# Adding the locality mask in sixteen pieces during the second FFN

**Trace summary.** How to read it: one execution, slowest core, us unless ns; L and a number is a source line. 1 busy time by engine, 2 the same in 40 slices (tenths; PEclk the granted TensorE clock), 3 DMA queues, 4 the chain that set the end, 5 groups by cost and what they waited for, 6 DMA issues and landing times.

```text
span 1445.4 us, 20776 instructions
## 1 busy us (share of the span) xinstructions
PE 1424.5 (99%) x6864; PEld 1185.4 (82%) x6864; DVE 870.8 (60%) x1113; ACT 747.6 (52%) x1216; POOL 88.8 (6%) x101
## 2 busy tenths in 40 slices
PE   9999999999999999999999999999999999999999
PEld 7888888778888888888878988888888898888887
DVE  5555575766555565555685665555657756566654
ACT  6444464656444454444535654444545465465553
POOL 2100110010000000000250000000013000000000
PEclk9999999999999999999999999999999999999999
DMA  9877746325555646556453145556575513555551
GB/s 304 243 224 217 219 159 204 117 67 162 191 185 189 202 154 202 187 180 203 163 182 118 45 142 193 189 189 201 178 209 168 175 59 101 175 166 184 182 184 54
DMA packets 189938, 248.21 MB, mean 172 GB/s; under 512 B 15194, under 2 KB 128101, under 8 KB 189760
## 3 DMA queue, kind: packets, MB, share of 16 engines
q1 hardware_dynamic: 187904, 241.35, 52.6%
q0 software_dynamic: 1984, 6.21, 1.8%
HBM read 246.33 MB, written 1.17 MB: 171 GB/s over the span
## 4 chain that ended last, share of the span: by engine, by line
PE 92%; DVE 4%; issue 2%; ACT 1%; POOL 1%; DMA 0%; SPq 0%; ACTq 0%; DVEq 0%
PE ps L271 26%; PE ps L273 26%; PE ps L272 26%; PE ps L759 2%; PE ps L795 2%; PE ps L554 1%; PE ps L784 1%; DVE wlo L264 1%; PE ps L284 1%; DVE h L475 1%; PE ps L366 1%; PE ps L961 1%; PE ps L285 1%; PE ps L289 1%; PE ps L331 1%
## 5 line engine op out<-in xcount | busy, mean ns | idle before, releaser
L264 DVE TENSOR_TENSOR wlo<-raw,whi 128x1024 fp32r<-128x1024 f32 x450 | 561.8, 1258 | 384.6 <-ACT whi L256 384.5
L256 ACT CAST whi<-raw 128x1024 fp32r<-128x1024 f32 x450 | 470.0, 1051 | 366.6 <-PE ps L273 350.0
L271 PE MATMUL ps<-whi,xhi 128*128 128x512 f32 x1280 | 500.7, 391 | 3.3 <-DVE wlo L264 3.3
L272 PE MATMUL ps<-wlo,xhi 128*128 128x512 f32 x1280 | 498.7, 390 | 0.0
L273 PE MATMUL ps<-whi,xlo 128*128 128x512 f32 x1280 | 498.6, 390 | 0.0
L271 PEld LDWEIGHTS ps<-whi,xhi 128*128 128x128 f32 x1280 | 240.6, 188 | 53.2 <-DVE wlo L264 3.8
L273 PEld LDWEIGHTS ps<-whi,xlo 128*128 128x128 f32 x1280 | 240.7, 188 | 50.3
L272 PEld LDWEIGHTS ps<-wlo,xhi 128*128 128x128 f32 x1280 | 240.8, 188 | 49.6
L271 PE MATMUL ps<-whi,thi 128*128 128x512 f32 x400 | 160.5, 401 | 0.0
L273 PE MATMUL ps<-whi,tlo 128*128 128x512 f32 x400 | 156.5, 391 | 0.0
L272 PE MATMUL ps<-wlo,thi 128*128 128x512 f32 x400 | 156.0, 390 | 0.0
(11 more groups left out here) (181 smaller groups left out, 1139.2 us busy)
## 6 DMA issues: line engine op xcount, KB each, us to landing
raw<-in_ffn_wg_dram SPq DMA_DIRECT2D x176, 256.0 KB, 2.9
raw<-in_ffn_wu_dram SPq DMA_DIRECT2D x176, 256.0 KB, 3.0
raw<-in_ffn_wd_dram SPq DMA_DIRECT2D x176, 256.0 KB, 3.0
raw<-in_w_ffn_up_dram SPq DMA_DIRECT2D x88, 256.0 KB, 3.5
raw<-in_w_in_dram SPq DMA_DIRECT2D x80, 256.0 KB, 3.2
raw<-in_diff_w_in_dram SPq DMA_DIRECT2D x48, 256.0 KB, 3.0
raw<-in_na_w_in_dram SPq DMA_DIRECT2D x48, 256.0 KB, 3.2
raw<-in_w_ffn_down_dram SPq DMA_DIRECT2D x44, 256.0 KB, 3.1
```

The lines of the kernel that those rows point to most:

```text
L256: nc.scalar.copy(whi[:, s], raw[:, s]).then_inc(s_hi, 1)
L264: nc.vector.tensor_tensor(wlo[:, s], raw[:, s], whi[:, s].bitcast(F32), ALU.subtract).then_inc(s_lo, 1)
L271: nc.tensor.matmul(outs[t], ahi[:, c], whi[:, s, i], start=start, stop=False)
L272: nc.tensor.matmul(outs[t], ahi[:, c], wlo[:, s, i], start=False, stop=False)
```

**Old kernel.**

| | before |
|---|---|
| median of the timed runs | 1448.38 us |
| span of the profiled execution, first to last instruction | 1445.4 us |
| TensorE matmul busy | 1424.5 us (99%) |
| VectorE busy | 870.8 us (60%) |
| ScalarE busy | 747.6 us (52%) |
| GpSimd busy | 88.8 us (6%) |
| low part, line 264, 450 times | mean 1258 ns |
| mean granted TensorE clock | 0.999 |
| granted clock from 741 to 762 us | 0.92 |

**Task.**

```
def first_block(...):                       # two layers
    h = h + 0.5 * rmsnorm(swiglu(rmsnorm(h)))          # FFN 1 of the layer
    m = diff_attention(u) or neighborhood_attention(u)  # layer 0, layer 1
    h = h + rmsnorm(m)
    h = h + 0.5 * rmsnorm(swiglu(rmsnorm(h)))          # FFN 2 of the layer

def neighborhood_attention(h, w_in, w_out, rpb):        # 16 heads, grid of 4 x 64 tokens
    q, k, v = split(h @ w_in, 3)
    # each query sees 16 columns around its own, in all 4 grid rows
    sc = q . k_win * scale + rpb[:, dr, dc]
    return softmax(sc) @ v_win  @ w_out
second_block(...)   # gated attention with two branches, then an FFN with a convolution
```

**Change tried.** The two additions of 128 x 4096 elements become sixteen of 128 x 512. They stand ahead of the post-norm of the second FFN in GpSimd's program, and piece i waits until TensorE has used weight unit 3i of that FFN. VectorE waits for sixteen pieces instead of two before the neighborhood attention.

```diff
+NAP = 16
...
             post_pool(pool, steps, 1, 1.0)
             pre_pool(pool, steps, 2)
+            pool.wait_ge(s_nab, 16 * GR * GR)
+            pool.wait_ge(s_cst2, 16)
+            for i in range(NAP):
+                t, rows = i // (NAP // NT), NAH * GR * NT // NAP
+                pool.wait_ge(s_used, used(n["f1"] + 3 * i))
+                v = nab[:, t].rearrange("p h (r c) -> p (h r) c", r=GR)[:, rows * (i % (NAP // NT)):rows * (i % (NAP // NT) + 1)]
+                nc.gpsimd.tensor_tensor(v, v, win.unsqueeze(1).broadcast_to([P, rows, GW]), ALU.add).then_inc(s_nar, 1)
             post_pool(pool, steps, 2, 0.5)
             pre_pool(pool, steps, 3)
             post_pool(pool, steps, 3, 0.5)
             pre_pool(pool, steps, 4)
             zero_pool(pool, 1, 4)
-            pool.wait_ge(s_nab, 16 * GR * GR)
-            pool.wait_ge(s_cst2, 16)
-            for t in range(NT):
-                v = nab[:, t].rearrange("p h (r c) -> p (h r) c", r=GR)
-                nc.gpsimd.tensor_tensor(v, v, win.unsqueeze(1).broadcast_to([P, NAH * GR, GW]), ALU.add).then_inc(s_nar, 1)
             post_pool(pool, steps, 4, 1.0)
...
             between = qkv_dve(1, n["qkv1"], 4, False)
-            dve.wait_ge(s_nar, 2)
+            dve.wait_ge(s_nar, NAP)
             attn_dve(dve, steps, 1, "na", between)
```

**Outcome.** About level: a run takes 0.34% less time than it did.

The changed kernel takes 1442.12 us (median of five runs, 1441.89 to 1443.65) beside 1447.26 us for the kernel before on the same chip. The ratio is 0.9966, with a 95% interval of 0.9955 to 0.9977: 5.1 us less. The span of the profiled execution goes from 1445.4 to 1440.3 us, the same 5.1 us. Lines of the file are one higher than before, so the split (the low part) is line 265 now, and the transposes of the hidden state are line 555.

The account below looks back on a forecast made before the run. TensorE, busy for 99% of the span, was taken to bound the kernel. Removing the QKV-stage loss gave 1448.4 - 5.2 = 1443.2 us, with nothing added for the pieces; 1443.3 us was predicted, between 1442.2 and 1445.3.

Parts of the forecast that it names:

- The size of the loss: QKV stage of the neighborhood layer: 3.50 us extra before one matmul start plus eight matmuls taking 3.52 instead of 1.81, together 5.2 us.
- slow matmuls: QKV stage, 742.42 to 745.94 us: eight matmuls take 3.52 us instead of 1.81, granted clock 0.92, counted in the 5.2 us.
- TensorE would not give the loss back later: After the QKV stage: all 5.2 us lie on the path to the end, as TensorE has no later idle time.
- A piece was put at 1.2 us: Second FFN: sixteen additions of about 19.6 / 16 = 1.2 us each, one per three weight units.
- No wait of TensorE was expected from the pieces: Second FFN: the ring covers a split losing 1.2 us; pieces start a whole unit before the gating.
- The other side that was named: Second FFN: VectorE falls behind, each piece's 1.2 us reaches TensorE, 19.6 us added, 5.2 gone, 1462.8 us; slower: chance 0.04.
- VectorE makes almost no progress beside a large GpSimd addition: QKV stage: three splits average 6,357 ns against a mean of 1,258 beside 19.6 us of additions; the six-unit ring runs dry.
- The argument from the place: Second FFN: pieces start a whole unit before the gating, four units before the low half is needed, so no TensorE wait.

**Why the prediction was right, and what it took too broadly.**

The main cause of the gain is the length of one GpSimd instruction, not its place. Two additions of 128 x 4096 held VectorE's split (the subtraction that gives a weight unit's low part, with two operands in SBUF) so that one took up to 9.4 us instead of 1.2; the ring of six weight units ran out, TensorE waited 3.34 us and then ran eight matmuls at half pace: 5.2 us by the trace, of which 5.1 us show in the time. With the sixteen pieces back to back at the old place in the QKV stage the kernel took 1442.21 us, beside 1442.12 us for the changed kernel and 1447.1 to 1447.3 us for the kernel before. With two undivided additions in the FFN it took 1455.0 us.

- The size of the loss was read from TensorE's starts: 3.50 us of gap and 1.71 us of slow matmuls, 5.2 us together. Measured: 5.1 us. The gap alone, which the list of waits gives as 3.3 us, would have been a third too little. That the slow matmuls belong to the loss holds for most executions of the kernel before, not for all: of fifteen executions taken beside the experiments' kernels, two took 1445.5 us at a mean granted clock of 1.000, the rest 1446.95 us or more at 0.999 or less. Neither of the two was profiled, so that they lacked the slow matmuls is argued and not shown.
- That TensorE would not give the loss back later was right: taken one by one, its matmuls start 5.17 us earlier in the changed kernel at 750 us and 5.07 us earlier at the end. The reason given, that TensorE has no later idle time, was too strong: in the kernel before it is idle for 3.7 us between 762 and 1440 us, and only 0.1 us of the loss came back there.
- A piece was put at 1.2 us and takes 1.30. No wait of TensorE was expected from the pieces, and none came: VectorE was busy 2.7 us longer in the FFN, and the gating kept its 1.1 us before the transposes. The other side that was named, 19.6 us of pieces that all reach TensorE and 1462.8 us in all, did not come.
- Too broad was that VectorE makes almost no progress beside a large GpSimd addition. The splits do not, but an evacuation (VectorE's copy of an accumulator out of PSUM) took its usual 0.74 us while one ran. GpSimd's memsets, which read nothing, did not hold splits at all: two beside them took 1.18 us each.
- The argument from the place (pieces start a whole unit before the gating) described the change well but wasn't needed: back to back in the QKV stage, the same pieces cause no wait of TensorE either.
- The time was put at 1443.3 us and came to 1442.12. The gain was sized to 0.1 us; the rest is the baseline, 1448.38 us as the median of the first three runs and 1447.26 us with two more.

A step failed in an expectation after it. With four additions at the old place, 1442.1 to 1443 us was expected, and 1445.95 us measured. The splits were timed to 0.4 us and the ring covered all but 0.3 us of them, but the evacuation of an accumulator behind four delayed splits was left out; TensorE waited 2.06 us for it and then ran slowly for nine matmuls.

**What to carry to other kernels.**

A GpSimd instruction that reads SBUF beside VectorE instructions with two SBUF operands is best cut so that one piece plus one VectorE instruction is shorter than the time in which the bottleneck uses up one unit. Here a piece that waited for its split took 2.3 us against 2.72 us and was free; one of 5.6 us was not, and no run shows where between them it begins to cost. With the short pieces the place did not matter (1442.12 and 1442.21 us). With the undivided additions it did: they cost 5.1 us in the QKV stage, where the ring of weight units took up part of the delay, and 12.9 us in the FFN, where the gating stood behind the delayed split. Look also at what stands behind the delayed instruction in the engine's order, not only at the buffer that it fills.

**What the runs showed of the hardware.**

The two engines take turns: with sixteen additions of 128 x 512 back to back, each split got in after the piece that it met, and none lasted over 2.35 us. With four of 128 x 2048 the same held: a split got in between any two, after up to 5.64 us.

The slow matmuls after a wait did not follow the length of the wait. After waits of 3.34 us (before), 5.53 us (two additions in the FFN) and 2.06 us (four in the QKV stage) the matmuls started 0.43 us apart, half pace, at a granted clock of 0.50 (the 1.2 GHz level; 743 to 745, 417 to 422 and 748 to 750 us of the three traces). The slow matmuls cost 1.6 to 2.4 us each time. After the 2.89 us wait of the first undivided addition in the FFN they went on at 0.23 us and 1.00 (the 2.4 GHz level; 350 to 360 us). Nor do executions of one kernel agree: with four additions, four of eleven show a mean granted clock of 1.000 and a time that leaves no room for a slow stretch, though none of the four was profiled. What makes the difference isn't settled here; a forecast does well to give such a wait a range, from its length to about 2 us more.
